# One encoder layer on one core: order of the first two output tiles, order of GpSimd's weight splits, and a pad ahead of h

## What was changed

Three things are changed. A tensor of 12 float32 values per partition is allocated ahead of `h`, so that `h` and what follows on the left side begin 64 bytes further on; nothing writes or reads the new tensor. In the first up step GpSimd makes the low halves of A21 and A22 ahead of the third block of T and of S3. For the first two tiles of the output projection the loop over tiles is now outside the loop over the six weight rows, so that tile 0 gets all of its rows, and signals, ahead of tile 1. No arithmetic is added or removed.

```diff
         before_h = ExitStack()
         wada_first = sb(before_h, "w_ada_first", [P, KD, 2 * D])
         before_h.close()
+        sb(top, "before_h_is_aligned", [P, 12])
         h = sb(top, "h", [P, 2, KD, T], F32R)
@@
                     tile_lo(1, A12)
                     sum_lo(1, S4)
+                    tile_lo(1, A21)
+                    tile_lo(1, A22)
                     block_lo(2)
                     sum_lo(1, S3)
-                    tile_lo(1, A21)
-                    tile_lo(1, A22)
                     block_lo(3)
@@
-                    for k in range(LATER):
-                        pe.wait_ge(sem("wo_lo"), k + 1)
-                        for t in range(2):
+                    for t in range(2):
+                        for k in range(LATER):
+                            if t == 0:
+                                pe.wait_ge(sem("wo_lo"), k + 1)
                             last = row_product(t, k, PASSES, False, k == LATER - 1)
-                            if k == LATER - 1:
-                                last.then_inc(sem("m_mm"), 1)
+                        last.then_inc(sem("m_mm"), 1)
```

## The computation

```python
h = rmsnorm(x, g_pre_mix) * (1 + sc1) + sh1
m = (ga * (o_a @ w_pa) + gb * ((bg * u) @ w_pb)) @ w_o      # token mixer, output projection
x = x + gt1 * rmsnorm(m, g_post_mix)
h = rmsnorm(x, g_pre_ffn) * (1 + sc2) + sh2
gate, val = split(h @ w_up); gate = causal_dwconv(gate)      # width 3
x = x + gt2 * rmsnorm((silu(gate) * val) @ w_down, g_post_ffn)
```

## Baseline

| what | value |
|---|---|
| measured time, median of 3 | 1759.62 us (1758.21 to 1759.68) |
| profiled execution | 1759.05 us, span 1757.3 us |
| TensorE matmul busy | 1712.3 us (97%) |
| TensorE weight load busy | 1601.4 us (91%) |
| VectorE, ScalarE, GpSimd busy | 854.0, 577.9, 786.8 us |
| granted TensorE clock, 840 to 870, 870 to 890, 890 to 960 us | 0.89, 0.91, 1.00 |
| TensorE busy in 960 to 1000, 1000 to 1040, 1040 to 1400 us | 39.31 of 40, 36.67 of 40, 360.00 of 360 |

### One profiled run, no edit

One profiled execution on the slowest core, in us unless ns is written; L12 is line 12 of the kernel. 1 busy time (PEld: TensorE's weight loads), 2 busy tenths in 40 slices (PEclk: granted clock), 3 DMA queues, 4 the chain that ended last, 5 costly groups with the idle time before them and its releaser, 6 DMA issues.

```text
span 1757.3 us, 24387 instructions
## 1 busy us (share of the span) xinstructions
PE 1712.3 (97%) x9613; PEld 1601.4 (91%) x9613; DVE 854.0 (49%) x1036; ACT 577.9 (33%) x889; POOL 786.8 (45%) x441
## 2 busy tenths in 40 slices
PE   5999999999999999999899999999999999999998
PEld 2899999999999999999688999999999999878786
DVE  5520234766764111322436998888888885010101
ACT  3531411333233112001444543343344344332321
POOL 2522322111111333434344776666666665755561
PEclk8999999999999999999899999999999999999999
DMA  9464524121111112110322232222322227968570
GB/s 376 158 226 154 151 70 120 49 73 49 49 43 43 40 49 72 53 49 18 132 95 90 66 107 102 94 89 97 102 102 92 100 90 284 359 230 305 189 278 36
DMA packets 176595, 214.60 MB, mean 122 GB/s; under 512 B 7299, under 2 KB 150386, under 8 KB 173426
## 3 DMA queue, kind: packets, MB, share of 16 engines
q1 hardware_dynamic: 173474, 201.48, 34.0%
q10 hardware_dynamic: 3024, 11.80, 1.8%
HBM read 166.01 MB, written 45.14 MB: 120 GB/s over the span
## 4 chain that ended last, share of the span: by engine, by line
PE 48%; DVE 2%; POOL 1%; issue 1%; ACT 1%; DMA 0%; DVEq 0%; ACTq 0%
PE p_up L2577 26%; PE p_down L2655 16%; PE p_m L2504 4%; PE p_m L2523 1%; DVE q L267 0%; POOL wup_combined L2036 0%; PE p_x1T L2515 0%; POOL wup_halves L2031 0%; POOL h_combined L2026 0%; DVE middle L2370 0%; DVE q L2342 0%; DMA wup_raw<-w_up 0%; DVE q L265 0%; ACT wup_raw L2245 0%; DVE h L2327 0%
## 5 line engine op out<-in xcount | busy, mean ns | idle before, releaser
L2577 PE MATMUL p_up<-h,wup_halves 128*128 128x384 f32 x1764 | 313.9, 335 | 1.9 <-ACT q L2154 1.2
L2577 PEld LDWEIGHTS p_up<-h,wup_halves 128*128 128x128 f32 x1764 | 306.8, 188 | 2.6 <-issue 1.5
L2655 PE MATMUL p_down<-h,h_combined 128*128 128x512 f32 x1188 | 278.1, 395 | 0.7 <-ACT wup_raw L2245 0.4
L2655 PEld LDWEIGHTS p_down<-h,h_combined 128*128 128x128 f32 x1188 | 222.6, 188 | 55.5 <-issue 1.5
L156 POOL TENSOR_TENSOR ws_halves<-ws_raw,ones 128x1024 fp32r<-128x1024 f32 (+1 forms) x48 | 78.3, 1631 | 369.7 <-PE p_levels_and_tokens L185 149.0
L185 PE MATMUL p_ring<-h,ws_halves 128*128 128x384 f32 x1152 | 228.8, 346 | 1.1 <-ACT middle L973 1.1
L2036 POOL TENSOR_TENSOR wup_combined<-middle,wup_combined 128x512 fp32r<-128x512 f32 x84 | 165.4, 1974 | 110.9 <-ACT wup_combined L2151 109.5
L185 PE MATMUL p_levels_and_tokens<-h,ws_halves 128*128 128x384 f32 x1152 | 202.6, 334 | 0.0
L185 PEld LDWEIGHTS p_ring<-h,ws_halves 128*128 128x128 f32 x1152 | 197.9, 189 | 5.0 <-issue 3.8
L2073 POOL TENSOR_TENSOR h<-middle,h 128x1024 fp32r<-128x1024 f32 x66 | 158.9, 2424 | 94.8 <-ACT h L2233 94.7
L185 PEld LDWEIGHTS p_levels_and_tokens<-h,ws_halves 128*128 128x128 f32 x1152 | 200.0, 188 | 0.5 <-issue 0.5
(11 more groups left out here) (291 smaller groups left out, 2356.7 us busy)
## 6 DMA issues: line engine op xcount, KB each, us to landing
middle<-w_down SPq DMA_DIRECT2D x66, 512.0 KB, 3.8
hidden_scratch<-mlp_hidden SPq DMA_DIRECT2D x44, 576.0 KB, 2.8
h_combined<-hidden_scratch SPq DMA_DIRECT2D x66, 384.0 KB, 5.0
wup_raw<-w_up SPq DMA_DIRECT2D x42, 512.0 KB, 3.9
w_ada_slice<-w_ada SPq DMA_DIRECT2D x16, 1024.0 KB, 7.8
ws_raw<-w_in SPq DMA_DIRECT2D x28, 512.0 KB, 3.9
w_ada_first<-w_ada SPq DMA_DIRECT2D x8, 1024.0 KB, 16.9
ws_raw<-w_bgate SPq DMA_DIRECT2D x16, 512.0 KB, 4.0
```

The costliest lines, as they stand in the source:

```text
L2577: last = pe.matmul(pu[:, bank, 0:G], weights[:, a, kt * P:(kt + 1) * P], moving[:, b, kt, :], start=(opens and j == 0 and kt == 0), stop=( ...
L2655: last = pe.matmul(out_slot(t)[:, half, :], hidden[:, a, tile * P:(tile + 1) * P], weights[:, b, half, :], start=(f == 0 and j == 0), stop ...
```

## On the chip

New time over old: 0.9914, so faster.

The changed kernel takes 1744.22 us (median of 4, 1743.5 to 1745.11) against 1759.65 us: a ratio of 0.9914 with a 95% interval of 0.9897 to 0.9931, or 15.4 us less. The forecast was 1752.7 us with a range down to 1748; about half of the gain was not foreseen.

What follows compares the result with a forecast made beforehand. TensorE, busy 97% of the span, was taken as the limit, with only gaps and slow stretches to win back. 1759.6 - 5.9 - 1.0 = 1752.7 us, with zero for the address shift; range 1748 to 1756.

Steps and rivals of the forecast that it cites:

- the term for the shift of addresses: Left side moved by 64 bytes, changing the address of h and what lies behind it: counted zero, range widened.
- The strongest way to the other side: New addresses slow some 9,600 matmuls' reads of h by about 1 ns each: about 1763 us; chance of over 0.2% slower 0.03.
- the forecast of 5.9 us: Behind the output projection's first two tiles: TensorE's 3.88 us gap goes, probably the slow clock too, 3.9 + 2.0 us.
- the forecast of 1.0 us: First up step: splitting A21 and A22 4.5 us earlier frees the next value weights' raw buffer earlier, worth 1.0 us.

## Looking back

### Why the prediction found the direction and half of the size

- **Main cause of the miss: the pad, counted at zero, is worth about as much as both new orders.** With the pad alone the kernel took 1751.1 us, 8.6 less than before; with both orders and no pad 1751.94 us, 7.7 less. Under the pad the 1,188 matmuls of the down projection, whose code isn't touched, went from 278.1 to 270.3 us. The step that failed was the term for the shift of addresses: "no row here shows a matmul or a transfer that is slow for its address, so I count zero". It measured 8.6 us, and that put the time below the stated range of 1748 to 1756 us. The strongest way to the other side was an address effect too, but with the wrong sign.
- **What the address does.** In the two products with 512 columns what counts is the distance between a matmul's stationary and its moving operand within a partition, not the place of either. Moving the other side of SBUF down by 64 bytes, with `h` back at its old place, gave the same 270.3 us (kernel 1745.59 us). Moving both sides towards each other, with both orders, took 1751.0 us, hardly less than the 1751.94 us with no side moved, and a pad of 192 bytes, which makes the distance a multiple of 128 but not of 256, gave 276.9 us. A 512-column matmul took 227 ns at a distance of 0 modulo 256 bytes, 229 to 230 at 192, 232 to 233 at 128 and 233 to 234 at 64 (place of the stationary minus place of the moving operand), in two different products.
- **It could have been seen.** Before, matmuls of the same shape (128x128 by 512 columns) took 278.1 us / 1,188 = 234 ns in the down projection and 11.00 us / 48 = 229 ns in the output projection, neither with idle time to speak of. Two rates for one shape ask for a reason; the prediction divided neither. Counting zero for the shift also had no test behind it: the rows could not speak of an address that no row had.
- **Behind the first two output tiles the forecast of 5.9 us held.** Tile 0 ended earlier, GpSimd finished the third tile's split 2.6 us before TensorE asked for it (867.9 against 870.53), the 3.88 us of idle disappeared, and the granted clock in that stretch rose from 0.91 to 1.00. With both orders and no pad the stages from the first rows to the up projection got 4.0 + 1.9 = 5.9 us shorter; in the changed kernel 4.1 + 2.5 = 6.6 us, the rest being faster matmuls.
- **In the first up steps the forecast of 1.0 us held in its mechanism.** GpSimd's earlier splits of A21 and A22, the value weights, were to bring the next value weights earlier, so that VectorE and then TensorE wait less. The splits came 5.7 us earlier and not 4.5, since the third block of T (4.5 us) and S3 (1.3 us) both stand behind them now. The idle time ahead of the TensorE product that waits for ScalarE's copy of an earlier one fell from 1.17 to 0.33 us, and VectorE's 0.99 us of waiting disappeared. With both orders and no pad the 21 later up steps got 0.9 us shorter. In the changed kernel they got 1.0 us shorter, but as a sum of other terms: 0.8 us of idle and nearly 2 us of faster matmuls (313.9 to 313.2 and 139.0 to 137.9 us) were won, and about 1.5 us given back where the granted clock fell to 0.57 over four microseconds and 12 matmuls took 3.88 in place of 2.34 us.
- **Sum.** 4.1 + 2.5 + 1.0 + 7.8 = 15.4 us by stage, where the forecast had 6.9. The medians differ by 15.4 us too, the two profiled executions by 14.3, since the first row began 1.1 us later in the second.

Why the distance costs time is not shown. In the traces a weight load (188 ns) overlaps the matmul before it, and a collision of the two reads would fit; that is argued only. That it is another engine is unlikely: before, the matmuls of the down projection started 233.3 to 233.4 ns apart in 25 of the 28 slices of 10 us of that stage (the other three hold a wait or transposes), also at its end, when GpSimd had no more weights to split; after, 226.5 to 227.6 ns in the same 25; and the new orders changed nothing in it. The Trainium skill, page "SBUF — State Buffer", section "SBUF: two separate sides", says that among the engines only the port pair shared by VectorE and GpSimd causes contention and that TensorE never waits on anyone; under its heading "A bandwidth-pool intuition that's wrong (but worth ruling out)" it gives weight loads a second, independent read port. By that rule the pad would be worth nothing; here the pad alone was worth 8.6 us, so the measurement decides.

### What to carry to other kernels

Where TensorE sets the time and loads weights for every matmul, divide busy time by count for each shape: two rates for one shape, with no idle time, point to something outside the schedule. Then try where the tensors lie: a few bytes of padding that brought stationary and moving operands to the same place modulo 256 bytes gave 2.8% (7.8 of 278 us) of the down projection's time here, with no instruction changed. A change that only moves addresses should be forecast with a wide range, and run alone.

### What was not expected of the hardware

- A 512-column fp32r matmul costs 227 ns or up to 234 ns by the distance of its two operands modulo 256 bytes, with a sign: 64 bytes costs about 4 ns more than 192. One pair of places speaks for a period of 256 bytes and not 512: at 128 and at 384 bytes modulo 512 the two products took 233.1 and 232.5 ns. A distance of 0 modulo 512 was not run.
- The 384-column matmuls felt it much less: those with the stationary operand on the right side (`wup_combined`) and the moving one on the left (`h`) went from a distance of 64 to one of 0 and took 47.1 us for 252 before and 48.7 after; the difference is the product at the slow clock (3.88 in place of 2.34 us).
- The pads also acted where the distance stayed as it was. In the products of `wup_combined` with `h_combined` both operands lie on the right side, at the same distance in every run, and yet they took 139.0 us before and 137.9 after. From start to start (means over 17 up steps), the second to sixth of the twelve matmuls behind a change from operands on the left to operands on the right took 175 to 185 ns before, the later ones 173 to 174, and after the change all took 173 to 174. So the distance within one product is not the whole account.
- The clock fell behind an idle time of 1.92 us that had not brought it down before. With the order of the tiles alone the product behind that gap took 2.33 us, in the run with a pad of 192 bytes 3.17 us:

```profile
1017.76 2.33 PE L2577 MATMUL p_up<-h,wup_combined 128*128 128x384 f32 x12 [1.92 <-ACT q L2154]
```

```profile
1016.89 3.17 PE L2578 MATMUL p_up<-h,wup_combined 128*128 128x384 f32 x12 [1.92 <-ACT q L2155]
```

  The first line is of the kernel with the order of the tiles alone, the second of the one with 192 bytes. The fall appeared in all five profiles in which a side had been moved and in none of the three others; why is open, and each is one execution.
